# Weight stream of a two-layer trunk on 8 cores: chunks loaded two by two, with rows of 16 KB

**Profiler page.** How to read it: one execution, slowest core, us unless ns; L and a number is a source line. 1 busy time by engine, 2 the same in 40 slices (tenths; PEclk the granted TensorE clock), 3 DMA queues, 4 the chain that set the end, 5 groups by cost and what they waited for, 6 DMA issues and landing times.

```text
span 353.0 us, 3909 instructions; the slowest of 8 cores (351.0 to 353.0 us)
## 1 busy us (share of the span) xinstructions
PE 317.8 (90%) x1535; PEld 196.4 (56%) x1535; DVE 159.5 (45%) x182; ACT 145.7 (41%) x168; POOL 27.0 (8%) x61
## 2 busy tenths in 40 slices
PE   8699999998999999999999999999899757676665
PEld 7264487776666888889888763532232212233333
DVE  3334756869968887897888520210120000000001
ACT  2416377866665777677777231411022010102001
POOL 1683100300000000000000003000000000000000
PEclk9699999999999889989999999998998999999999
DMA  7999999999999999999999999999999999999991
GB/s 190 313 332 342 342 340 338 344 339 347 340 318 349 330 337 348 342 340 345 335 341 329 337 337 345 331 351 321 351 341 339 334 336 342 313 340 334 342 337 53
DMA packets 16847, 115.29 MB, mean 327 GB/s; under 512 B 1894, under 2 KB 2150, under 8 KB 3900
## 3 DMA queue, kind: packets, MB, share of 16 engines
q1 hardware_dynamic: 16652, 114.90, 96.3%
q10 hardware_dynamic: 176, 0.13, 0.2%
HBM read 114.76 MB, written 0.26 MB: 326 GB/s over the span
## 4 chain that ended last, share of the span: by engine, by line
PE 65%; DMA 29%; DVE 3%; ACT 2%; issue 1%; SPq 0%; DVEq 0%; ACTq 0%
DMA ring<-stream 29%; PE psum L620 12%; PE psum L622 12%; PE psum L621 12%; PE psum L654 8%; PE psum L643 8%; PE psum L611 3%; PE psum L601 3%; PE psum L712 1%; DVE ring_lo L1201 1%; PE psum L715 1%; ACT w_hi L360 1%; PE psum L1010 1%; PE psum L788 1%; PE psum L771 1%
## 5 line engine op out<-in xcount | busy, mean ns | idle before, releaser
L1201 DVE TENSOR_TENSOR ring_lo<-ring,w_hi 128x2048 fp32r<-128x2048 f32 x47 | 107.4, 2289 | 30.1 <-ACT w_hi L360 29.8
L360 ACT ACTIVATE w_hi<-ring 128x2048 fp32r<-128x2048 f32 x47 | 89.7, 1915 | 31.8 <-PE psum L622 28.1
L654 PE MATMUL psum<-ring,nT 128*64 128x512 f32 (+2 forms) x288 | 62.7, 567 | 12.4 <-DMA ring<-stream 12.1
L620 PE MATMUL psum<-w_hi,n_lo 128*128 128x512 f32 (+1 forms) x120 | 48.1, 401 | 0.0
L654 PEld LDWEIGHTS psum<-ring,nT 128*64 128x64 f32 x288 | 20.1, 139 | 48.3 <-issue 44.9
L622 PE MATMUL psum<-w_hi,n_hi 128*128 128x512 f32 (+1 forms) x120 | 46.7, 389 | 0.0
L621 PE MATMUL psum<-ring_lo,n_hi 128*128 128x512 f32 (+1 forms) x120 | 46.6, 388 | 0.0
L1010 PE MATMUL psum<-ring,hT 128*64 128x256 f32 x176 | 21.2, 385 | 11.0 <-DMA ring<-stream 11.0
L643 PE MATMUL psum<-ring,nT 128*128 128x512 f32 (+1 forms) x64 | 27.8, 591 | 3.2 <-DMA ring<-stream 3.2
L1406 DVE SCALAR_TENSOR_TENSOR gate<-psum,rstd,gate 128x512 f32<-128x512 f32 (+2 forms) x9 | 6.3, 703 | 54.0 <-PE psum L654 53.1
L620 PEld LDWEIGHTS psum<-w_hi,n_lo 128*128 128x128 f32 x120 | 23.6, 197 | 5.6 <-issue 1.6
(11 more groups left out here) (211 smaller groups left out, 335.8 us busy)
## 6 DMA issues: line engine op xcount, KB each, us to landing
ring<-stream SPq DMA_DIRECT2D x101, 1024.0 KB, 12.4
ring<-stream SPq DMA_DIRECT2D x8, 768.0 KB, 9.1
x<-x_main SPq DMA_DIRECT2D x1, 668.0 KB, 6.3
poolw<-pool_w SPq DMA_DIRECT2D x1, 512.0 KB, 13.8
ring<-stream SPq DMA_DIRECT2D x1, 512.0 KB, 10.4
ring<-stream SPq DMA_DIRECT2D x2, 256.0 KB, 7.0
xe<-x_extra SPq DMA_DIRECT2D x1, 256.0 KB, 10.7
out<-mix SPq DMA_DIRECT2D x1, 160.0 KB, 1.8
```

The costliest lines, as they stand in the source:

```text
L360: return nc.scalar.activation(dst, src, ACT.Copy, scale=scale)
L620: nc.tensor.matmul(out, lhs_lo[:, k, :], hi, start=start, stop=False)
L654: mm = nc.tensor.matmul(psum[h * HALF:(h + 1) * HALF, bank, 0:width], lhs(k), w[:, 2 * i + h, :], start=k == k_first, stop=k == k_last)
L1201: nc.vector.tensor_tensor(ring_lo[n % SLOTS][:, 0:WIDTHS[n]], ring[n % SLOTS][:, 0:WIDTHS[n]], w_hi[:, j % HI_SLOTS, 0:WIDTHS[n]].bitcast( ...
```

**Old kernel.**

- time, median of 3 runs (range): 354.47 us (354.24 to 355.0)
- profiled execution, its span: 354.71 us, 353.0 us
- spans of the cores: 351.0 to 353.0 us
- mean granted clock of the cores: 0.893 to 0.970
- busy TensorE, VectorE, ScalarE: 317.8, 159.5, 145.7 us
- moved by DMA: 115.29 MB in 16847 packets, mean 327 GB/s

**Task.**

```python
for l in range(DEPTH):
    h = rmsnorm(x, norm_mix[l])
    proj = h @ w_in[l]                       # 1024 x 1280: u, q, k, v
    a = multiscale_pool(u, pool_w[l], pool_scale[l]) @ w_branch_pool[l]
    q, k = rope(q, pos), rope(k, pos)
    b = swa_sink_attention(q, k, v, sinks[l]) @ w_branch_attn[l]
    gates = jax.nn.sigmoid(h @ w_gate[l] + b_gate[l])      # 1024 x 2048
    x = x + (g_a * a + g_b * b) @ w_out[l]
    h2 = rmsnorm(x, norm_ffn[l])
    x = x + (jax.nn.silu(h2 @ w_ffn_gate[l]) * (h2 @ w_ffn_up[l])) @ w_ffn_down[l]  # D_FF 2816
return rmsnorm(x, norm_final)
```

**Modification.** Chunks 6 to 105 form 50 loads of two chunks each, with rows that hold both chunks side by side (16 KB for most); the host lays out the stream so. The first six and the last six chunks stay single. The ring is the same memory, as 8 tiles of two slots. A pair waits for the products of both chunks whose slots it takes, and for the landing of the load that holds chunk last - 4, so two pairs are under way at most. Users of a chunk wait for its whole load.

```diff
--- before.py
+++ after.py
@@ -137,6 +137,12 @@
 WIDTHS = [sum(w for _, _, _, w in tiles) for _, tiles in CHUNKS]
 OFFSETS = [P * sum(WIDTHS[:n]) for n in range(len(CHUNKS) + 1)]
 
+
+PAIRED = range(6, len(CHUNKS) - 6)
+LOADS = [(n,) if n not in PAIRED else (n, n + 1) for n in range(len(CHUNKS)) if n not in PAIRED or n % 2 == 0]
+
+LOAD_OF = [i for i, load in enumerate(LOADS) for _ in load]
+
 DONE = {label: n + 1 for n, (label, _) in enumerate(CHUNKS)}
 
 LAST = len(CHUNKS) - 2
@@ -145,6 +151,13 @@
 
 PLAIN = [0, 1, 2, 3, 4] + [n for n, (label, _) in enumerate(CHUNKS) if label in ((0, "ffn_gate", 0), (0, "ffn_up", 0))][0:2]
 SPLIT = [n for n, (label, _) in enumerate(CHUNKS) if label[0] == 0 and n not in PLAIN]
+
+
+def arrived(n):
+
+    i = LOAD_OF[n]
+    at = LOADS[i][0] % SLOTS
+    return at, 16 * sum(load[0] % SLOTS == at for load in LOADS[:i + 1])
 
 
 def trunk(nc, x_main, x_extra, stream, pool_w, gate_bias, final_gain, out):
@@ -164,7 +177,8 @@
 
 
         ring_at = end[0]
-        ring = [tile(f"ring{i}", [P, SLOT]) for i in range(SLOTS)]
+
+        ring = [tile(f"ring{i}", [P, 2 * SLOT]) for i in range(SLOTS // 2)]
 
         ring_lo = [tile(f"ring_lo{i}", [P, SLOT], F32R, at=ring_at + 4 * SLOT * i) for i in range(SLOTS)]
         w_hi = tile("w_hi", [P, HI_SLOTS, SLOT], F32R)
@@ -316,26 +330,36 @@
         S[0].update({name: sem(name) for name in ("kvA_moved", "ue_moved")})
         block = ctx.enter_context(nc.Block())
 
+        def place(n):
+
+            first = LOADS[LOAD_OF[n]][0]
+            at = n % 2 * SLOT if n == first else WIDTHS[first]
+            return ring[n % SLOTS // 2][:, at:at + WIDTHS[n]]
+
         @block.sync
         def _(sp):
             sp.dma_start(x[:], x_main).then_inc(x_in, 16)
-            for n, w in enumerate(WIDTHS):
+            for load in LOADS:
+                n, last = load[0], load[-1]
                 if n >= SLOTS:
 
-                    sp.wait_ge(products, n - SLOTS + 1)
-                if n >= FLIGHT:
-
-                    sp.wait_ge(landed[(n - FLIGHT) % SLOTS], 16 * ((n - FLIGHT) // SLOTS + 1))
-                if n == SLOTS + 1:
+                    sp.wait_ge(products, LOADS[LOAD_OF[last - SLOTS]][-1] + 1)
+                if last >= FLIGHT:
+
+                    at, count = arrived(last - FLIGHT)
+                    sp.wait_ge(landed[at], count)
+                if n == SLOTS:
 
                     sp.wait_ge(e_done, 1)
-                sp.dma_start(ring[n % SLOTS][:, 0:w], stream[OFFSETS[n]:OFFSETS[n + 1]].rearrange(
-                    "(p w) -> p w", w=w)).then_inc(landed[n % SLOTS], 16)
+                w = sum(WIDTHS[m] for m in load)
+                at = n % 2 * SLOT
+                sp.dma_start(ring[n % SLOTS // 2][:, at:at + w], stream[OFFSETS[n]:OFFSETS[last + 1]].rearrange("(p w) -> p w", w=w)
+                             ).then_inc(landed[n % SLOTS], 16)
                 if n == 0:
                     sp.dma_start(xe[:], x_extra).then_inc(xe_in, 16)
                 if n == 8:
                     sp.dma_start(poolw[:], pool_w).then_inc(poolw_in, 16)
-                if n == DONE[0, "ffn_both", 5] + SLOTS - 1:
+                if DONE[0, "ffn_both", 5] + SLOTS - 1 in load:
 
                     for strip in range(4):
                         sp.dma_start(bias[32 * strip:32 * strip + 1], gate_bias[strip:strip + 1, 1, :]
@@ -362,11 +386,12 @@
             def split_hi(j):
 
                 n = SPLIT[j]
-                act.wait_ge(landed[n % SLOTS], 16 * (n // SLOTS + 1))
+                at, count = arrived(n)
+                act.wait_ge(landed[at], count)
                 if j >= HI_SLOTS:
 
                     act.wait_ge(products, SPLIT[j - HI_SLOTS] + 1)
-                move(w_hi[:, j % HI_SLOTS, 0:WIDTHS[n]], ring[n % SLOTS][:, 0:WIDTHS[n]]).then_inc(hi_ready, 1)
+                move(w_hi[:, j % HI_SLOTS, 0:WIDTHS[n]], place(n)).then_inc(hi_ready, 1)
 
             for l in range(DEPTH):
                 s = S[l]
@@ -593,9 +618,10 @@
 
                 n = taken[0]
                 taken[0] += 1
-                pe.wait_ge(landed[n % SLOTS], 16 * (n // SLOTS + 1))
+                at, count = arrived(n)
+                pe.wait_ge(landed[at], count)
                 k, w = shape
-                return ring[n % SLOTS][:, 0:k * w].rearrange("p (k w) -> p k w", k=k)
+                return place(n)[:, 0:k * w].rearrange("p (k w) -> p k w", k=k)
 
             def turn(bank, n, src, width=P):
                 return nc.tensor.transpose(psum[:, bank, n * width:(n + 1) * width], src, ident[0:width, 0:width])
@@ -645,7 +671,7 @@
 
             def whole(n, n_k, width):
 
-                return ring[n % SLOTS][:, 0:n_k * width].rearrange("p (k w) -> p k w", k=n_k)
+                return place(n)[:, 0:n_k * width].rearrange("p (k w) -> p k w", k=n_k)
 
             def folded(bank, lhs, w, ks, k_first, k_last, width):
 
@@ -1198,7 +1224,7 @@
 
                 n = SPLIT[j]
                 dve.wait_ge(hi_ready, j + 1)
-                nc.vector.tensor_tensor(ring_lo[n % SLOTS][:, 0:WIDTHS[n]], ring[n % SLOTS][:, 0:WIDTHS[n]],
+                nc.vector.tensor_tensor(ring_lo[n % SLOTS][:, 0:WIDTHS[n]], place(n),
                                         w_hi[:, j % HI_SLOTS, 0:WIDTHS[n]].bitcast(F32), ALU.subtract
                                         ).then_inc(lo_ready, 1)
 
@@ -1529,9 +1555,10 @@
     a = {n: np.asarray(v) for n, v in inputs.items()}
 
     parts = []
-    for (l, _, _), tiles in CHUNKS:
-        chunk = np.concatenate([a[n][l, k * P:(k + 1) * P, c:c + w] for n, k, c, w in tiles], axis=1)
-        parts.append(chunk.reshape(-1))
+    for load in LOADS:
+        rows = np.concatenate([a[n][CHUNKS[m][0][0], k * P:(k + 1) * P, c:c + w]
+                               for m in load for n, k, c, w in CHUNKS[m][1]], axis=1)
+        parts.append(rows.reshape(-1))
     stream = np.concatenate(parts)
     pool_w = np.ascontiguousarray(a["pool_w"].transpose(2, 0, 1, 3))
     gate_bias = np.ascontiguousarray(a["b_gate"].reshape(DEPTH, 4, BANK).transpose(1, 0, 2))
```

**Outcome.** Change in run time: -0.33%.

| | before | changed |
|---|---|---|
| time, median (range, runs) | 355.0 us (354.24 to 355.72, 22) | 353.5 us (351.96 to 359.53, 22) |
| ratio to before, 95% interval | | 0.9967 [0.9953, 0.998] |
| profiled execution, its span | 354.71 us, 353.0 us | 352.75 us, 351.0 us |
| spans of the cores | 351.0 to 353.0 us | 348.0 to 351.0 us |
| packets moved by DMA | 16847 | 9646 |

The change makes the kernel 0.33% faster, 1.2 us by the ratio. The one execution at 359.53 us, with a lower clock on one die, is not in the ratio.

What follows compares the result with a forecast made beforehand. The prediction took the weight stream to bound the kernel, with TensorE hiding it up to 252 us. One term, 3 us for packets saved, with the tail unchanged, gave 351.5 us, range 341 to 357.

Steps and rivals of the forecast that it cites:

- held by its weight stream: Whole kernel: DMA engines busy from first slices to last at 313 to 351 GB/s, the sync queue waiting mostly for landings.
- My point at which the stream takes over, 252 us: TensorE hides the stream up to 252 us; from there the chain is 91.4 us of DMA pieces and 8.1 us tail.
- My 27 us of idle TensorE behind 252 us: Of 93 us after 252, TensorE idles some 27, so the gain may be up to 15 us.
- the same bytes in longer rows: Paired chunks: same bytes in half the packets, gaining only what a packet costs beside its bytes.
- the price of the packets saved: Paired part of the stream: 1% of the 100 MB that change, 3 us gained.
- 46 ns per packet: Line through 6 KB packets (302 ns) and 8 KB packets (388 ns); 16 KB would run near 360 GB/s.
- a sixth of it: Share of the line's first estimate taken as forecast: 1% of the 100 MB that change, 3 us.
- Their landing time: Eight 6 KB-row loads: 9.1 us against 12.4, ratio 0.73 where bytes give 0.75, so no cost per packet.
- the coarseness: While TensorE waits for the stream: a chunk is free for use only with its pair, up to 3.1 us later.
- The other side: After a landing only 2 MB is under way; if engines run dry, 50 loads lose about 0.1 us each: 359 us.

**Why the direction was right and the size was not.**

**The bound.** I said the kernel is held by its weight stream. That held: the DMA share stayed at 0.99 to 1.01 on every core from 100 to 200 us in every run. Two profiled executions of the changed kernel show how little TensorE matters: in one the slowest core was granted 0.82 of the clock from 100 to 200 us, in the other 1.00, and they took 352.75 and 353.66 us. My point at which the stream takes over, 252 us, was that of core 0 alone; on the slowest core of the changed kernel, with a mean granted clock of 0.883, TensorE is the chain until 308.6 us. My 27 us of idle TensorE behind 252 us, from which I took up to 15 us of gain, was misread too: before the change core 0 idled 23.9 us there, core 1 24.8, and the other six 8.6 to 12.6. The Trainium skill, HBM Reference, Specifications (TRN2), puts the share of a core at about 358 GB/s of its pair's 716. The traces of the kernels with rows of 8 and 16 KB, with all eight cores at 336 to 340 GB/s, lie 5 to 6% below and agree; no run here had a core alone.

**The cause of the gain.** I said that the same bytes in longer rows would move a little faster. That is the main cause of the measured 0.33% (355.0 to 353.5 us, ratio 0.9967, and 0.9965 when repeated). With pairs issued in the same way but rows of 8 KB, the kernel took 354.0 us beside 353.39 for the kernel before, ratio 1.0018: the gain is gone. With rows of 4 KB on the kernel before it took 361.48 us, ratio 1.0223. On this one chip the stream from 20 to 250 us ran at 333.1 GB/s with rows of 4 KB, 338.6 with 8 KB and 342.1 with 16 KB (two pairs under way, pairs to chunk 89 only), as a mean of the cores; the last two differ in that stretch by the rows alone. Whether the engine's own work per packet or the pattern in which DRAM is read makes the difference, these runs do not tell; both changed together.

**The step that failed: a sum of one term.** I forecast 3 us off and 351.5 us, all of it the price of the packets saved, and put the pairing itself at nothing. Measured were 1.2 us off. On one chip, long rows instead of rows of 8 KB were worth 2.3 us (pairs to chunk 89 only), 2.8 us (three pairs under way in place of two) and, on another chip, 2.2 us (two pairs in place of three); none of the three differs by the rows alone. Compared at equal depth but not side by side, 1.0018 to 0.9966, they were worth 1.8 us. So the term was somewhat too large, and the other part of the miss is what pairs gave back: with rows of 8 KB, pairs were 0.18% slower than single chunks with two under way (interval 0.9999 to 1.0038) and 0.32% slower with three (1.0018 to 1.0046), 0.6 and 1.1 us. How the shortfall, 3 us less 1.2, divides between the two stays open.

**The luck in that term.** I had drawn a line through the stretch with rows of 6 KB (some 325 GB/s) and those with 8 KB (338), got 46 ns per packet, and took a sixth of it, 7.7 ns, a guess between that line and the zero that the landing times suggested; no row gave the sixth. The prices measured within one chip are 5.7 to 8.8 ns, and 4.8 ns by the comparison that is not side by side: that the sixth came near was luck. The line was no measure of packets. The 325 was core 0 from 300 to 320 us, where the mean of the cores was 329.2 GB/s; the same eight single loads with rows of 6 KB, in the kernel with pairs to chunk 89 only, passed that stretch at 343.1, more than most stretches with rows of 8 KB. Their landing time, 9.1 us against 12.4 for 1 MB, which I held against the line as a sign of no cost at all, was no measure either: in that later kernel it was 9.5 against 12.1 while the rate was higher.

**What the pairs gave back.** The cause is not shown. The rates say where: from 20 to 250 us the changed kernel was ahead, 340.8 GB/s against 339.1, and from 250 to 335 us no longer, 336.5 against 336.4, although its rows are long there too. With pairs to chunk 89 only and single chunks behind it ran this last part at 339.8, in another stretch of runs, and took 351.69 us, ratio 0.995 [0.9937, 0.9964], which meets 0.9967 within the intervals. I had named the coarseness as a risk: a chunk is free for use only with its pair. What it can do is seen on core 3 of the changed kernel, whose chain ends with TensorE taking chunks in one go behind the last piece of the stream that it waited for (start us, us, what):

```profile
319.52 12.71 DMA ring<-stream
332.27 12.11 PE psum L1036 x92
```

That core was not the slowest, 349.2 us against 351.0. The cores also ended further apart: in the repeat of the changed kernel their mean span fell by 2.0 us against the kernel before (352.0 to 350.0), that of the slowest, which counts, by 1.4 (353.3 to 351.9).

**The other side.** I feared that with one load of 2 MB left under way the engines would run dry, 5 us in all. No such loss was seen: the share was 0.99 to 1.00 over the stream with two pairs (only from 320 to 338 us was it 0.985 on the mean core against 0.995 before, some 0.2 us by my estimate), and with rows of 8 KB a third pair under way gave 1.0032 against 1.0018. With rows of 16 KB the third pair gave 351.2 us, ratio 0.9934 against 0.9965, the one sign that depth may count there; these two ran on different chips, as did the two with rows of 8 KB, and no run settles it.

**The load size.** The Trainium skill, DMA: Bandwidth & Descriptors, Rules for kernel authors, asks for 128 partitions and at least 1 MiB per DMA for full bandwidth. Nearly all loads here had that before the change, and the runs show nothing gained beyond it: 2 MB a load at the same row length came to ratio 1.0018.

**What to carry to other kernels.**

When a stream with large loads already keeps the DMA engines at a share of 0.99 with rows of 8 KB, doubling the rows is worth tenths of a per cent, and halving them costs two per cent; batching more bytes into a load at the same row length gained nothing here, and may cost a little. A sum with a gain must also hold a term for what the change gives back. A cost per packet read from one short stretch must first be held against the same stretch in another execution. A gain of this size is told by ratios on one chip, and a control that keeps the issue and puts back the rows names its cause; it should run on the same chip as the changed kernel.

**What the runs showed that I had not expected.**

The cost of a packet is not seen to change between 4 and 16 KB: on one chip it was 7.8 ns per packet of an engine from 8 to 4 KB and 7.4 ns from 8 to 16 KB, by the times of 361.48, 354.0 and 351.69 us. By the intervals the first is uncertain by some 1 ns and the second by some 3 ns. Since halving the rows adds twice the packets that doubling saves, it costs more than doubling gains.

TensorE's granted clock differed between the two profiles of the changed kernel and hardly moved the time. From 100 to 200 us, on the slowest core, first in one profile, then in the repeat:

```profile
100.00:200.00 100.00, 100.00 (x408) 81.36 (x407) 77.43 (x52) 64.67 (x47) 0.00 (x0) 0.82 1.00 341
```

```profile
100.00:200.00 100.00, 100.00 (x468) 79.39 (x467) 84.99 (x58) 67.87 (x50) 0.00 (x0) 1.00 1.00 339
```

TensorE, busy all the time in both, did 408 matmuls at 0.82 and 468 at the full clock (2.4 GHz), 13% fewer. The sync queue waited less than 1 us for free slots in both, so the 16 slots of the ring held the difference, and TensorE, which waited for the stream at the end in both, caught up there.
